# Order of the phi products in decode NSA, and the loads of five stages issued one stage sooner

## The diff under test

In sc the products of phi's first layer are issued four groups in a row, for keys and then for values, with turns of two groups ahead of the first four, of three between, and of three behind. A class PromptInputs holds the keys, queries and tables of pab and pc. The keys and first two queries of pab are loaded during sa once two of its four rounds have their values, its first three tables after three rounds, and ScalarE scales the keys at the end of sa; keys, three queries and three tables of pc are loaded at the start of pcmp, ahead of that stage's stores, and scaled behind its second copy. The first four weight pieces of out_ab are loaded at the end of pab's queue, and the bias tables and gates of sc on SyncE during pc. The buffers are laid out accordingly.

```diff
-def prompt_attention_phase(nc, name, branches, pairs, hT, vec_up, tok, keep, tok_loads=(), sel_bias=None, ahead=None):
+class PromptInputs:
+
+
+
+    def __init__(self, branches, pairs, hT, vec_up, kT, q, table, signals):
+        self.branches, self.pairs, self.hT, self.vec_up = branches, pairs, hT, vec_up
+        self.kT, self.q, self.table = kT, q, table
+        self.k_in, self.k_scaled, self.q_in, self.t_in = signals
+        self.groups = [b["kv"] // 2 if b["kv"] == b["heads"] else b["kv"] for b in branches]
+        self.k_loads = sum(1 if b["kv"] == b["heads"] else 2 for b in branches)
+
+    def load_keys(self, sp):
+        for br, b in enumerate(self.branches):
+            n = self.groups[br]
+            if b["kv"] == b["heads"]:
+                rows = self.hT[b["k"]:b["k"] + b["kv"] * HD, 0:SEQ].rearrange("(g e) t -> e g t", e=P)
+                sp.dma_start(self.kT[:, br, 0:n, :], rows).then_inc(self.k_in, 16)
+            else:
+                rows = self.hT[b["k"]:b["k"] + b["kv"] * HD, 0:SEQ].rearrange("(g e) t -> e g t", e=HD)
+                for half in range(2):
+                    sp.dma_start(self.kT[half * HD:(half + 1) * HD, br, 0:n, :], rows).then_inc(self.k_in, 16)
+
+    def load_query(self, sp, m):
+        q_row = self.pairs[m][0]
+        sp.dma_start(self.q[m % 3], self.hT[q_row:q_row + P, 0:SEQ]).then_inc(self.q_in[m % 3], 16)
+
+    def load_table(self, sp, m):
+        br, h = self.pairs[m][2][0]
+        head0 = (self.branches[br]["kind"] * N_HEADS + self.branches[br]["h0"] + h) * LU
+        sp.dma_start(self.table[:, m % 3, :, :], bass.AP(tensor=self.vec_up.tensor, offset=head0,
+                                                         ap=[[1, P], [LU, 2], [1, SEQ + P]])).then_inc(self.t_in[m % 3], 16)
+
+    def scale_keys(self, act):
+        act.wait_ge(self.k_in, 16 * self.k_loads)
+        for br in range(len(self.branches)):
+            keys = self.kT[:, br, 0:self.groups[br], :]
+            act.mul(keys, keys, SCALE).then_inc(self.k_scaled, 1)
+
+
+def prompt_attention_phase(nc, name, pre, tok, keep, tok_loads=(), late=(), sel_bias=None, ahead=None, next_w=None):
...
         @block.sync
         def _(sp):
-            for br, b in enumerate(branches):
-                n = groups[br]
-                if b["kv"] == b["heads"]:
-                    rows = hT[b["k"]:b["k"] + b["kv"] * HD, 0:SEQ].rearrange("(g e) t -> e g t", e=P)
-                    sp.dma_start(kT[:, br, 0:n, :], rows).then_inc(k_in, 16)
-                else:
-                    rows = hT[b["k"]:b["k"] + b["kv"] * HD, 0:SEQ].rearrange("(g e) t -> e g t", e=HD)
-                    for half in range(2):
-                        sp.dma_start(kT[half * HD:(half + 1) * HD, br, 0:n, :], rows).then_inc(k_in, 16)
-            for m, (q_row, place, members) in enumerate(pairs):
-                if m == 1:
-                    for dst, src in tok_loads:
-                        sp.dma_start(dst, src).then_inc(v_in, 16)
-                if m == 3 and ahead is not None:
+            for dst, src in tok_loads:
+                sp.dma_start(dst, src).then_inc(v_in, 16)
+            for m in late:
+                pre.load_query(sp, m)
+            for m in range(3, len(pairs)):
+                sp.wait_ge(logit_ready, 2 * per_pair * (m - 2))
+                pre.load_query(sp, m)
+                sp.wait_ge(shifted_ready, 2 * per_pair * (m - 2))
+                pre.load_table(sp, m)
+                if ahead is not None and m == 3:
                     ahead.load(sp)
-                if m >= 3:
-                    sp.wait_ge(logit_ready, 2 * per_pair * (m - 2))
-                sp.dma_start(q[:, m % 3, :], hT[q_row:q_row + P, 0:SEQ]).then_inc(q_in[m % 3], 16)
-                if m >= 3:
-                    sp.wait_ge(shifted_ready, 2 * per_pair * (m - 2))
-                br, h = members[0]
-                head0 = (branches[br]["kind"] * N_HEADS + branches[br]["h0"] + h) * LU
-                sp.dma_start(table[:, m % 3, :, :], bass.AP(tensor=vec_up.tensor, offset=head0,
-                                                            ap=[[1, P], [LU, 2], [1, SEQ + P]])).then_inc(t_in[m % 3], 16)
+                if ahead is not None and m == 5:
+                    ahead.load_tables(sp)
+            if next_w is not None:
+                for k in range(4):
+                    load_w_out(sp, keep, next_w, k, keep.first_w_in[k])
...
-        kv = pre.kv + [p.sb(f"kv{i}", [P, STRIDE * 256])[:, :] for i in range(3, SLOTS)]
+        kv = pre.kv + spare
...
         @block.sync
         def _(sp):
             selection.load(sp)
+            sp.wait_ge(out_ready, 2)
+            ahead.load_keys(sp)
+            for m in range(2):
+                ahead.load_query(sp, m)
+            sp.wait_ge(out_ready, 3)
+            for m in range(3):
+                ahead.load_table(sp, m)
...
                     copy_keys(m + 1, 1)
+            ahead.scale_keys(act)
...
-def output_phase(nc, name, w_out, g, b, next_up, keep):
+def load_w_out(sp, keep, w_out, k, done):
+
+
+    w = keep.ring.flat.rearrange("p (s c) -> p s c", s=4)
+    sp.dma_start(w[:, k % 4, :], w_out[k * P:(k + 1) * P, :]).then_inc(done, 16)
...
-        w_in = [p.sem(f"w_in{k}") for k in range(KC)]
+        w_in = list(first_w_in) + [p.sem(f"w_in{k}") for k in range(len(first_w_in), KC)]
...
         def _(sp):
-            for k in range(KC):
+            for k in range(len(first_w_in), KC):
                 if k >= 4:
                     sp.wait_ge(low, 2 * (k - 4) + 2)
                     sp.wait_ge(pair_used, (k - 4) // 2 + 1)
-                sp.dma_start(w[:, k % 4, :], w_out[k * P:(k + 1) * P, :]).then_inc(w_in[k], 16)
+                load_w_out(sp, keep, w_out, k, w_in[k])
...
             sp.dma_start(mask[:, :, :], io["c_cmp_mask"]).then_inc(loaded, 16)
+            ahead.load_keys(sp)
+            for m in range(3):
+                ahead.load_query(sp, m)
+                ahead.load_table(sp, m)
             store_rows(sp, stores, keep)
             sp.wait_ge(keep.pending, keep.pending_count)
...
                 act.copy(pT[:, i % 2, :], tps[:, :]).then_inc(copied, 1)
+                if i == 1:
+                    ahead.scale_keys(act)
             mix_in(NQ - 1)
...
+    def load_tables(self, sp):
+        sample_table(sp, self.nat, self.vec, KIND_FULL, 0, N_HEADS, 0, LS, self.keep.c_t_in)
+        sample_table(sp, self.nat_w, self.vec, KIND_WIN, 0, N_HEADS, PAST - C_WIN, C_WIN + NS, self.keep.c_t_in)
+        with self.nc.allow_non_contiguous_dma(reason="gates, one per partition"):
+            for br in range(3):
+                for b in range(NB):
+                    src = bass.AP(tensor=self.hT.tensor, offset=(C_G + br * N_HEADS) * T + SEQ + b * NS, ap=[[T, N_HEADS], [1, NS], [1, 1]])
+                    sp.dma_start(self.gate[:, br, b:b + 1], src).then_inc(self.keep.c_t_in, 16)
...
+        pT, pwT, gate, nat, nat_w, t_in = pre.pT, pre.pwT, pre.gate, pre.nat, pre.nat_w, keep.c_t_in
...
-        LOADS = 4 + 3 * NB + 2 * NS
-
-        def load_gates(e, batches):
-            with nc.allow_non_contiguous_dma(reason="gates, one per partition"):
-                for br in range(3):
-                    for b in batches:
-                        src = bass.AP(tensor=hT.tensor, offset=(C_G + br * N_HEADS) * T + SEQ + b * NS, ap=[[T, N_HEADS], [1, NS], [1, 1]])
-                        e.dma_start(gate[:, br, b:b + 1], src).then_inc(loaded, 16)
+        LOADS = 4
...
                 sp.dma_start(k_new[:, a, :], hT[C_KV + s * P:C_KV + (s + 1) * P, SEQ:T]).then_inc(loaded, 16)
-            load_gates(sp, range(0, NB // 2))
-            sample_table(sp, nat_w, vec, KIND_WIN, 0, N_HEADS, PAST - C_WIN, LW, loaded)
             for b in range(NB):
                 if b >= 2:
                     sp.wait_ge(win_out, b - 1)
...
                 if c < NB:
+                    for i in (4, 5):
+                        turn_x(c, i)
                     for f in range(4):
                         hidden(c, 0, f)
-                        turn_x(c, 4 + f)
+                    for i in (6, 7):
+                        turn_x(c, i)
+                    turn_k(c, 0)
                     for f in range(4):
                         hidden(c, 1, f)
-                        turn_k(c, f)
+                    for i in range(1, 4):
+                        turn_k(c, i)
                 if b >= 0:
                     turn_p(b, 0)
...
-            sample_table(act, nat, vec, KIND_FULL, 0, N_HEADS, 0, LS, loaded)
-            load_gates(act, range(NB // 2, NB))
             for b in range(-1, NB):
                 c = b + 1
                 if c < NB:
@@ -2913,7 +2964,7 @@
                     for i in range(4):
...
                 if b < 0:
-                    act.wait_ge(loaded, 16 * LOADS)
+                    act.wait_ge(t_in, 16 * pre.TABLE_LOADS)
                     act.activation(gate[:, :, :], gate[:, :, :], ACT.Exp, scale=-1.0).then_inc(gated, 1)
...
```

(84 more changed lines are left out.)

16 lines of the change are left out of this document (2 added, 14 removed).

## What the kernel has to compute

```python
def compress(k, pe, w1, b1, w2):
    b, L = k.shape[:2]
    nch = L // CMP_STRIDE
    ch = k[:, :nch * CMP_STRIDE].reshape(b, nch, CMP_STRIDE, KV_C, HEAD_DIM)
    ha = jnp.einsum('bcjge,jef->bcgf', ch, w1[:CMP_STRIDE])
    hb = jnp.einsum('bcjge,jef->bcgf', ch, w1[CMP_STRIDE:])
    const = jnp.einsum('je,jef->f', pe, w1) + b1
    h = jax.nn.gelu(ha[:, :-1] + hb[:, 1:] + const)
    return jnp.einsum('bcgf,fe->bcge', h, w2)
...
def nsa_sparse(q, q_pos, kc, vc, ks_blk, vs_blk, tab):
...
        lc = jnp.einsum('bqgjd,bcgd->bqgjc', qg, kc) * SCALE
        pc, _ = masked_softmax(lc, (c_end[None, :] <= pb[:, None])[None, :, None, None, :])
        o_cmp = jnp.einsum('bqgjc,bcgd->bqgjd', pc.astype(vc.dtype), vc)
...
        _, bidx = lax.top_k(score, n_top)
...
        ls = jnp.einsum('bqgjd,bgqkd->bqgjk', qg, kg) * SCALE
        bias = tab_g[kv_ix, t5_bucket(dist)].transpose(0, 2, 1, 4, 3)
        ps, _ = masked_softmax(ls + bias, (dist >= 0).transpose(0, 2, 1, 3)[:, :, :, None, :])
        o_slc = jnp.einsum('bqgjk,bgqkd->bqgjd', ps.astype(vg.dtype), vg)
...
def c_sample(x, w_in, pe, w1, b1, w2, tab, cache_kv, page_table, state_win):
    n = x.shape[1]
    q, kv, g = c_project(x, w_in)
    pos = PAST_LEN + jnp.arange(n)
    rows = jnp.concatenate([gather_pages(cache_kv, page_table), kv[:, :, :4]], 1)
    o_cmp, o_slc = nsa_cmp_slc(q, pos, rows, pe, w1, b1, w2, tab)
    win = jnp.concatenate([state_win, kv[:, :, 4:]], 1)
    k_pos = PAST_LEN - C_BUF + jnp.arange(C_BUF + n)
    o_win = window_attend(q, pos, win[:, :, 0], win[:, :, 1], k_pos, tab)
    return gate_merge(g, o_cmp, o_slc, o_win), kv[:, :, :4], win[:, -C_BUF:]
...
def ab_prompt(x, w_in, tab):
    b, S = x.shape[:2]
    qa, ka, va, qi, ki, wi, qb, kb, vb = ab_project(x, w_in)
    pos = jnp.arange(S)
    o_a = dsa_attend(qa, qi, wi, pos, ka, va, ki, tab)
    tab_b = tab[:, H_A:]
    o_b = combine_dilations([dilated_prompt(qb, kb, vb, w, d, tab_b) for w, d in DILATIONS])
    mix = jnp.concatenate([o_a, o_b.reshape(b, S, H_B * HEAD_DIM)], -1)
    return mix, jnp.stack([ka, va], 2), ki, last_rows(jnp.stack([kb, vb], 2), B_BUF)
...
def conv_ffn(x, prev, w_up, conv_w, conv_b, w_down):
    n = x.shape[1]
    ext = jnp.concatenate([prev, x @ w_up], 1)
    c = conv_b + conv_w[0] * ext[:, :n]
    for j in range(1, CONV_W):
        c = c + conv_w[j] * ext[:, j:j + n]
    gate, val = jnp.split(c, 2, axis=-1)
    return (jax.nn.gelu(gate) * val) @ w_down, ext[:, n:]
...
```

## Baseline

| what | value |
|---|---|
| median of 3 runs | 2283.09 us (2282.4 to 2285.43) |
| the profiled execution's own time | 2278.52 us |
| its span | 2276.7 us |
| TensorE (PE) busy | 2006.9 us, 88% |
| VectorE (DVE) busy | 1228.2 us, 54% |
| ScalarE (ACT) busy | 896.6 us, 39% |
| PE busy from 1500 to 1700 us (decode NSA) | 98% |
| PE busy from 1400 to 1500 us | 79%, granted clock 0.90 |
| split of a 128x2048 weight piece, mean | ACT cast 1.910 us, DVE subtraction 1.756 us |

### Its profile

The page is one execution under the profiler, slowest core; times in us unless marked ns, Lnnn a source line. Parts: engine busy times, 40 slices in busy tenths (PEclk is TensorE's granted clock), DMA queues, the critical chain, the costliest instruction groups (busy, mean ns, idle before and its releaser), DMA issues. The chain is left out here.

```text
span 2276.7 us, 40502 instructions
## 1 busy us (share of the span) xinstructions
PE 2006.9 (88%) x15288; PEld 1641.5 (72%) x15288; DVE 1228.2 (54%) x2551; ACT 896.6 (39%) x1520; POOL 152.7 (7%) x445
## 2 busy tenths in 40 slices
PE   7996787759879999999798599799997799999997
PEld 5994465535569999876597455567775599999675
DVE  4224598877565555534622378544444745564445
ACT  2210454437424454433211277444443235443431
POOL 3001100100001111000000000001000011111000
PEclk9997799879999999999798599899998899999998
DMA  6357798532326656522245271233321266564421
GB/s 168 126 186 231 208 385 310 227 122 67 118 72 220 209 194 212 173 79 85 74 115 150 73 229 34 50 153 117 140 94 63 77 203 203 194 216 161 139 79 70
DMA packets 170269, 342.80 MB, mean 151 GB/s; under 512 B 38494, under 2 KB 107150, under 8 KB 166138
## 3 DMA queue, kind: packets, MB, share of 16 engines
q1 hardware_dynamic: 153054, 200.79, 27.9%
q10 hardware_dynamic: 13116, 85.19, 11.1%
q0 software_dynamic: 3968, 55.06, 6.2%
HBM read 313.44 MB, written 98.40 MB: 181 GB/s over the span
## 5 line engine op out<-in xcount | busy, mean ns | idle before, releaser
L235 PE MATMUL ffn_acc<-x_h,ffn_wh 128*128 128x288 f32 x1408 | 303.5, 297 | 12.3 <-DVE ffn_wl L227 12.3
L235 PE MATMUL ffn_acc<-x_l,ffn_wh 128*128 128x288 f32 x1408 | 302.8, 297 | 0.0
L235 PE MATMUL ffn_acc<-x_h,ffn_wl 128*128 128x288 f32 x1408 | 302.5, 297 | 0.0
L235 PEld LDWEIGHTS ffn_acc<-x_h,ffn_wh 128*128 128x128 f32 x1408 | 228.2, 190 | 13.2 <-DVE ffn_wl L227 13.1
L235 PEld LDWEIGHTS ffn_acc<-x_l,ffn_wh 128*128 128x128 f32 x1408 | 228.1, 190 | 0.0
L235 PEld LDWEIGHTS ffn_acc<-x_h,ffn_wl 128*128 128x128 f32 x1408 | 228.1, 190 | 0.0
L227 DVE TENSOR_TENSOR ffn_wl<-ring,ffn_wh 128x2048 fp32r<-128x2048 f32 (+1 forms) x88 | 154.3, 1756 | 74.4 <-ACT ffn_wh L2151 74.4
L2097 PE MATMUL ffn_acc<-ffn_wh,x_h 128*128 128x512 f32 x352 | 143.7, 408 | 7.8 <-DVE ffn_wl L227 7.8
L2168 ACT COPY ffn_ext<-ffn_acc 128x288 f32<-128x288 f32 x88 | 35.4, 402 | 272.2 <-PE ffn_acc L235 267.7
L2099 PE MATMUL ffn_acc<-ffn_wh,x_l 128*128 128x512 f32 x352 | 139.8, 397 | 0.0
L2098 PE MATMUL ffn_acc<-ffn_wl,x_h 128*128 128x512 f32 x352 | 139.2, 395 | 0.0
(11 more groups left out here) (452 smaller groups left out, 4141.9 us busy)
## 6 DMA issues: line engine op xcount, KB each, us to landing
out_s_b_kv<-state_b_kv ACTq DMA_DIRECT2D x80, 768.0 KB, 7.8
ring<-ffn_up SPq DMA_DIRECT2D x44, 1024.0 KB, 5.4
ring<-ffn_down SPq DMA_DIRECT2D x44, 512.0 KB, 3.4
sb_k<-state_b_kv SPq DMA_DIRECT2D x8, 2048.0 KB, 11.0
sb_v<-state_b_kv SPq DMA_DIRECT2D x8, 2048.0 KB
proj_ab_w<-w_in_ab SPq DMA_DIRECT2D x11, 1024.0 KB, 5.4
ring<-w_in_c SPq DMA_DIRECT2D x7, 1024.0 KB, 5.4
hT_ab<-proj_ab_stage ACTq DMA_DIRECT2D x22, 288.0 KB, 2.1
```

The source lines that it names most:

```text
L235: done = pe.matmul(o, weights, x, start=start, stop=stop)
```

## On the chip

The kernel now needs 2.4% less time.

| | before | after |
|---|---|---|
| median | 2282.74 us (2275.99 to 2285.43) | 2225.32 us (2222.26 to 2230.6) |
| span of the profiled execution | 2276.7 us | 2228.7 us |

The ratio is 0.9755, with a 95% interval of 0.9725 to 0.9785: the changed kernel is 57 us faster. The work stayed the same, so the shares of busy time on the page hardly move; what went is idle time, and in decode NSA (sc) time between instructions that the busy rows count as busy (TensorE's busy time fell from 2006.9 to 1993.0 us). These are the first lines of the changed kernel's page.

The account below looks back on a forecast made before the run. TensorE was taken to idle at four stage starts awaiting loads and their first use, and to be itself the limit inside decode NSA (98% busy). Stage starts 32 plus order 10 made 42 us: 2283 - 42 = 2241 us, range 2224 to 2261.

Parts of the forecast that it names:

- five terms of the sum: Gains of 10, 5, 7 and 10 us at four stage starts, and 10 from the order of products: 42 us.
- the clock: Whole kernel: less idling may hold the clock up a little; no size given.
- The order of the products: Decode NSA: six of eight pairs of changes go, some 0.3 us each, for eight requests: 14 us, 10 after a deduction.
- the 4 us taken back: Decode NSA: bunched turns wait for their copies more often, so 4 us come off the 14, leaving 10.
- The start of decode NSA: Decode NSA: of a 12.0 us wait for ScalarE, which issues 20 loads before its first copy, 10 us gained.
- Prompt attention of C: Its start: of a 10.8 us wait for keys, 7 us gained, since scaling joins the compression stage's latency chain.
- Prompt attention of A and B: Its start: of a 14.4 us wait for scaled keys, about 4 us stay, 10 gained.
- The output projection: Behind prompt attention of A and B: of 7.5 us for first split weights, about 1.8 stay, 5 gained.
- The rival for a slower end: Loads move waits into compression and decode A, returning 32 us; bunches stall 3 us a request: about 2293 us; slower: 0.02.

## Review

### Why the sum came out too small

The kernel went from 2282.74 to 2225.32 us, 57 us, where 42 were forecast: 2241, with a range of 2224 to 2261. The direction, the places and the price of the changes on TensorE were right. The time lies 1.3 us inside the range's lower end, and that is partly luck: in a second comparison the changed kernel took 2218.48 us, 5.5 below that end. Of the five terms of the sum three were too small, one was nearly right and one too large; the clock, named without a number, was worth a little, and a part beyond the sum of the stages stays unplaced.

**The main cause.** The larger part of the gain is idle time of TensorE at four stage starts, 35.4 us, which the earlier loads took away; the other part is the order of phi's products, about 15 us. Of 52.6 us that the changed stretches lost in the profile, 29.2 are in decode NSA: 12.0 for a wait that went, about 15 for the order (8 requests, 13.33 us of phi each before and 11.45 after), about 2 for the clock. The other 23.4 are at three stage starts. With only the new order put into the kernel before, it ran 0.9945 times as long (0.9918 to 0.9972) and decode NSA took 15.9 us less. With only the earlier loads it ran 0.9822 times as long (0.9798 to 0.9847), 35 to 46 us less, in the second of two comparisons; the first gave 0.9897 (0.984 to 0.9955). Decode NSA took 15.9 and 12.7 us less in the two profiles of the loads alone, so its parts add up only to within a few us.

**The order of the products: the step that failed is the 4 us taken back.** The prediction saw that changing from products to turns (transposes) and back costs TensorE about 0.3 us, put 14 us on six pairs of changes less for each of eight requests, and took 4 off because bunched turns would wait more for their copies. The price was right, the deduction was not: one request's phi, with every wait inside it, became 1.88 us shorter with 11 changes less, and 8 x 1.88 = 15. The two parts from which the price was read were off in opposite ways, which nearly cancels: from start to start four turns more cost 0.43 us, not 0.38, and a group of products 0.89, not 0.97 (two groups in a row took 1.99 us and four 3.77). Among the changed kernel's waits of PE within decode NSA there is no row of a turn that waits for a copy of chunk rows or keys. The wait that comes closest behind the bunches, that of the value products for copied probabilities, is 3.1 us in all:

```profile
PE sc_outp L2854 <- DVE sc_pT L2948: 3.1, 7, 0.4
```

Before, the same view showed 3.5:

```profile
PE sc_outp L2806 <- DVE sc_pT L2895: 3.5, 8, 0.4
```

So three PSUM buffers in rotation were enough for runs of three groups of turns.

**What the price is.** It is that of changing the array's form. With the products in runs of two groups instead of four, at 8 changes a request instead of 4, phi took 12.09 us instead of 11.45; at 15 changes it took 13.33: 0.16 to 0.18 us a change throughout. When the products were made over all 128 rows, still alternating with turns group by group, a pair of groups ran at 0.111 us a pass (the trace lists each fp32 product as two passes) with no extra time at the changes, and four turns took 0.43 us where they take 0.59 beside 64-row products. The Trainium skill states this on its page "TensorEngine Tiling (Array Packing)", under Key Properties: changing the tiling mode, not merely the tile, drains the engine. The trace agrees, and puts 0.16 to 0.18 us on each change here.

Both values also stand in the changed kernel's timeline, in the attention of one request: four turns take 0.59 us between value products of 128 rows by 64 columns, and 0.43 between logits over the full array. So half of the columns cost the turns as much as half of the rows, and such changes are still left in this stage.

```profile
1572.33 0.66 PE L2735 MATMUL sc_tps<-ident,sc_shifted 128*128 128x128 f32 x4
1572.92 0.69 PE L2854 MATMUL sc_outp<-sc_v,sc_pT 128*64 128x64 f32 x16
...
1587.82 0.60 PE L2735 MATMUL sc_tps<-ident,sc_kv 128*128 128x128 f32 x4
1588.25 0.29 PE L2813 MATMUL sc_logit<-sc_kwT,sc_q_blk 128*128 128x8 f32 x2
```

**The start of decode NSA: 10 forecast, about 14 measured.** The prediction named the wait of 12.0 us for ScalarE and counted 10 of it. Its timeline in the kernel before shows what it did: its queue issued 8 table loads in 5.04 us and 12 gate loads in 7.76 us ahead of the first copy (ACTq is the queue of ScalarE).

```profile
1454.45 5.04 ACTq L1080 DMA_DIRECT2D sc_pT<-vec  x8
1459.52 7.76 ACTq L2648 DMA_DIRECT2D sc_gate<-hT_c  x12
1467.32 1.56 ACT L2888 COPY sc_xT<-sc_tps 128x512 f32<-128x512 f32 x3 [15.05 <-issue]
```

Issued by SyncE a stage earlier, they left none of the wait, and the 2 us that the prediction kept back for it, without a reason, were not needed. About 2 more came from the clock, which the prediction named and put at nothing. Over the first 48 us of the stage before, with the 12.0 us of idling in them, PE's granted clock was 0.79 of full speed, a mean of its two levels of 1.2 and 2.4 GHz; over the first 33.1 us of the stage after, without them, it was 0.90. The columns are the stretch and its length, busy time of PE, PEld, DVE, ACT and POOL, then the granted clock, the DMA share and GB/s; first the kernel before, then the changed one.

```profile
1454.50:1502.50 48.00, 31.48 (x232) 21.46 (x233) 16.18 (x54) 12.59 (x27) 2.86 (x2) 0.79 0.50 145
```

```profile
1436.40:1469.50 33.10, 28.44 (x242) 20.38 (x242) 16.44 (x56) 13.18 (x28) 2.86 (x2) 0.90 0.47 171
```

What that cost is read from the first groups behind the wait, in the timeline of PE before: 1467.96 to 1473.91 us for four turns and two pairs, 5.95 us, where the same groups at full clock take 0.59 + 2 x 1.68 = 3.95.

```profile
1467.96 1.11 PE L2687 MATMUL sc_tps<-ident,sc_kv 128*128 128x128 f32 x4 [11.98 <-ACT sc_xT L2888]
1469.00 2.08 PE L2707 MATMUL sc_logit<-sc_xT,sc_w 64*128 64x128 f32 x16
1471.01 1.12 PE L2687 MATMUL sc_tps<-ident,sc_kv 128*128 128x128 f32 x4
...
1473.91 1.16 PE L2707 MATMUL sc_logit<-sc_xT,sc_w 64*128 64x128 f32 x16
```

That size is a rough one. From the stage's first turn to the next request's first products the kernel before took 48.1 us, and the kernel with only the earlier loads 33.4 and 35.3 in two profiles: 0.8 to 2.6 us beyond the 12.0 of the wait.

**Prompt attention of C: 7 forecast, 9.3 measured.** Some 2 us were taken off because the scaling of the keys moved into the compression stage, whose work is a chain of short waits. The scaling is there, 2.00 us on ScalarE in the changed kernel's timeline, and it holds up the activation behind it, but ScalarE then still idles for 2.32 us ahead of its next copy:

```profile
1267.83 2.00 ACT L586 ACTIVATE pc_kT<-pc_kT 128x1024 f32<-128x1024 f32 x2
1269.73 0.62 ACT L2505 ACTIVATE pcmp_pr<-pcmp_lg 128x512 f32<-128x512 f32 x1
1272.67 1.07 ACT L2501 COPY mixT<-pcmp_out 128x512 f32<-128x512 f32 x2 [2.32 <-PE pcmp_out L2488]
```

Before, the copy at the same place stood behind 4.21 us of idling, so the scaling filled a gap:

```profile
1282.10 1.07 ACT L2459 COPY mixT<-pcmp_out 128x512 f32<-128x512 f32 x2 [4.21 <-PE pcmp_out L2446]
```

The waits of PE for VectorE's weights in that stage are 10.0 us in both kernels, and from its first product to its last the stage takes 49.8 us in both. The chain ran through VectorE, and 2 us on ScalarE were beside it.

**Prompt attention of A and B: 10 forecast, 10.6 measured. The output projection: 5 forecast, 3.5 measured.** The first was sized well. In the second the term was mis-sized: 1.8 us were left for the split of a weight piece, half of the mean of a piece twice as wide. What is left is a wait of 3.9 us in which a chain runs whose other links the estimate had not counted. The last output of the stage ahead is copied (0.69 us) and cast (0.62); only behind that, in ScalarE's order, comes the cast of the first weight piece (1.04) and then its subtraction on VectorE (1.22). Both last are over half of the mean of a piece twice as wide. These are rows of the changed kernel's timeline at that stage's start:

```profile
576.83 0.69 DVE L770 COPY mixT<-pab_out 128x512 f32<-128x512 f32 x1 [3.02 <-PE pab_out L695]
577.81 0.62 ACT L1854 CAST out_ab_mh<-mixT 128x512 fp32r<-128x512 f32 x1 [2.18 <-PEq L104]
578.33 1.04 ACT L1856 CAST out_ab_wh<-ring 128x1024 fp32r<-128x1024 f32 x1
...
579.41 1.22 DVE L227 TENSOR_TENSOR out_ab_wl<-ring,out_ab_wh 128x1024 fp32r<-128x1024 f32 x1 [0.26 <-ACT out_ab_wh L1856]
...
580.68 0.50 PE L1815 MATMUL out_ab_acc<-out_ab_wh,out_ab_mh 128*128 128x512 f32 x1 [3.91 <-DVE out_ab_wl L227]
```

**The rival for a slower end did not come.** It held that early loads only move their waits into the stage ahead, and that bunched turns stall for 3 us a request. The stages that took the loads kept their times (decode A took 87 us before and after from its first turn to its last value products, the compression stage 49.8, prompt attention of C, which took the loads of decode NSA, 149.4 and 150.1), and the turns did not stall.

**What stays open.** The medians fell by 57 us in one comparison and 60 in another, the changed stretches by 53 and 54 in the two profiles. The difference lies in stages that kept their work: in the first profile they took about 5 us more than before, in the second about 8 less. A single one of them scatters by up to 9.5 us between profiled executions of this study's kernels, and no run here tells scatter from an effect. The same holds for the order put on top of the earlier loads: it took 23 us off the median, where the timeline of phi shows 15.

### What to carry to other kernels

Where 64-row products alternate with 128-row work on TensorE, count the changes and put like beside like: 0.16 to 0.18 us for each change made 15 us of 2,280 here, and rows that show PE 98% busy do not show it, only the distance between the starts of groups does. When a stage opens with a long wait, look at what the queue of the engine it waits for issues first: 20 loads took ScalarE 12.8 us, and SyncE's queue carried them a stage earlier, in a stage that took 149.4 us before and 150.1 after. Before time is taken off a gain for work moved elsewhere, look whether the engine that gets it is on that stage's chain or has gaps.

### What the runs showed of the hardware that was not expected

The price of a change depends on the array's form and not on the kind of work: the same alternation with products over all 128 rows showed none, at 0.111 us a pass, against 0.16 to 0.18 us for each change with 64-row halves, and turns between products of half the columns showed it too (0.59 us for four, against 0.43). And after 12.0 us of idling what takes 3.95 us at full clock took 5.95; with the wait gone the stage's first request gained 0.8 to 2.6 us beyond the wait itself in two profiles.
